# A two-layer decoder trunk: RMSNorm roots applied at PSUM evacuation, halves of x made block by block, layers unrolled

**Trace summary.** One profiled execution on the slowest core, in us unless ns is written; L12 is line 12 of the kernel. 1 busy time (PEld: TensorE's weight loads), 2 busy tenths in 40 slices (PEclk: granted clock), 3 DMA queues, 4 the chain that ended last, 5 costly groups with the idle time before them and its releaser, 6 DMA issues. The chain is left out here.

```text
span 2662.1 us, 39647 instructions
## 1 busy us (share of the span) xinstructions
PE 2494.7 (94%) x15322; PEld 2383.9 (90%) x15322; DVE 1102.4 (41%) x2091; ACT 573.7 (22%) x1281; POOL 869.5 (33%) x1344
## 2 busy tenths in 40 slices
PE   3999899989999999999869999899999999999998
PEld 2987878989999999999858778789899999999997
DVE  6636484252222222222366456744422222222224
ACT  4036444121000100001130363432111110001002
POOL 3322112343333333333233222123433333333331
PEclk8999999989999999999979999999999999999999
DMA  3200101111111111111121001010111111111111
GB/s 140 98 28 25 40 17 59 48 48 40 47 47 47 39 47 47 46 41 47 41 104 43 24 33 33 26 65 32 56 47 47 39 47 47 47 39 47 47 44 69
DMA packets 47214, 128.68 MB, mean 48 GB/s; under 512 B 4272, under 2 KB 21872, under 8 KB 46320
## 3 DMA queue, kind: packets, MB, share of 16 engines
q1 hardware_dynamic: 38192, 110.91, 12.1%
q10 hardware_dynamic: 8928, 16.55, 1.8%
HBM read 116.10 MB, written 13.37 MB: 49 GB/s over the span
## 5 line engine op out<-in xcount | busy, mean ns | idle before, releaser
L555 PE MATMUL acc<-h_hi,w_hi 128*128 128x384 f32 (+1 forms) x3360 | 1121.5, 334 | 55.3 <-POOL h_lo L513 30.0
L556 PE MATMUL acc<-h_lo,w_hi 128*128 128x384 f32 (+1 forms) x3360 | 1101.4, 328 | 0.0
L557 PE MATMUL acc<-h_hi,w_lo 128*128 128x384 f32 (+1 forms) x3360 | 1099.0, 327 | 0.0
L555 PEld LDWEIGHTS acc<-h_hi,w_hi 128*128 128x128 f32 x3360 | 644.6, 192 | 83.6 <-POOL h_lo L513 36.2
L556 PEld LDWEIGHTS acc<-h_lo,w_hi 128*128 128x128 f32 x3360 | 645.8, 192 | 0.6
L557 PEld LDWEIGHTS acc<-h_hi,w_lo 128*128 128x128 f32 x3360 | 644.6, 192 | 0.0
L487 POOL TENSOR_TENSOR w_hi<-w_raw,const 128x32 fp32r<-128x32 f32 x186 | 50.0, 269 | 1634.3 <-PE acc L557 1566.8
L495 POOL TENSOR_TENSOR w_lo<-w_raw,w_hi 128x256 fp32r<-128x256 f32 x744 | 544.6, 763 | 15.5
L1487 DVE TENSOR_TENSOR tmp_a<-silu_g,acc 128x384 f32<-128x384 f32 x132 | 68.8, 521 | 873.8 <-PE acc L557 873.8
L1502 DVE TENSOR_TENSOR x<-x,acc 128x384 f32<-128x384 f32 (+1 forms) x528 | 272.8, 520 | 203.6 <-PE acc L557 201.3
L555 PE MATMUL acc<-hid_hi,w_hi 128*128 128x384 f32 (+1 forms) x1056 | 342.4, 324 | 0.0
(11 more groups left out here) (187 smaller groups left out, 1772.0 us busy)
## 6 DMA issues: line engine op xcount, KB each, us to landing
w_raw<-units SPq DMA_DIRECT2D x186, 512.0 KB, 3.2
park<-x ACTq DMA_DIRECT2D x2, 2112.0 KB, 15.1
x<-park ACTq DMA_DIRECT2D x2, 2112.0 KB, 9.5
x<-x_t SPq DMA_DIRECT2D x2, 1536.0 KB, 8.8
y_t<-x SPq DMA_DIRECT2D x4, 768.0 KB, 3.5
rope<-tables SPq DMA_DIRECT2D x2, 1056.0 KB, 7.9
s<-state_in ACTq DMA_DIRECT2D x4, 512.0 KB, 4.8
state_s<-s SPq DMA_DIRECT2D x2, 1024.0 KB
```

Of the source, the lines that this page charges most:

```text
L555: nc.tensor.matmul(out, wh, hi, start=first, stop=False)
L556: nc.tensor.matmul(out, wh, lo, start=False, stop=False)
L557: return nc.tensor.matmul(out, wl, hi, start=False, stop=last)
```

**Starting point.**

| | before |
|---|---|
| time, median of 3 executions | 2664.55 us (2661.29 to 2670.7) |
| the profiled execution: its own time | 2663.93 us |
| its span in the profile | 2662.1 us |
| TensorE matmul busy | 2494.7 us (94%) |
| TensorE weight loads busy | 2383.9 us (90%) |
| VectorE busy | 1102.4 us (41%) |
| ScalarE busy | 573.7 us (22%) |
| GpSimd busy | 869.5 us (33%) |
| mean granted TensorE clock | 0.97 |

**Task.**

```python
def _rmsnorm(x, g):
    return x * lax.rsqrt(jnp.mean(x * x, axis=-1, keepdims=True) + NORM_EPS) * g

def _layer(x, ...):
    h = _rmsnorm(x, norm_attn)
    gq, gk, gv, ga, gg, sq, sk, sv = split(h @ w_in)
    o_gla = _rmsnorm(_gla(gq * 64**-0.5, gk, gv, gate(ga)), gla_norm) * silu(gg)
    o_swa = attend(_rope(sq), _rope(sk), sv)              # window 128, sinks
    x = x + concat([o_gla, o_swa]) @ w_o
    h = _rmsnorm(x, norm_ffn)
    return x + (silu(h @ w_gate) * (h @ w_up)) @ w_down   # inner width 2816

# two layers, then y = _rmsnorm(x, norm_final); states and caches are outputs too
```

**Modification.** The halves that the projections read are now those of x · gain, without the root. The root is one number per token, so it is multiplied in where PSUM is evacuated: into the rope tables for the SWA queries and keys, and on VectorE for all other projections, which ScalarE evacuated before; gate tiles of the feed-forward part are scaled ahead of the silu and again after it. The high half of a block is made by ScalarE and the low half by VectorE as soon as the block is final: after its last addition in the down-projection for the next layer, and in the output projection for the feed-forward part. GpSimd, not VectorE, adds the squares. The first two units of a layer (`U_SK`, `U_SV`) go to six banks of their own before the sums are asked for, and the feed-forward part uses six PSUM banks in place of three. Layers and the first and last feed-forward turns are unrolled, every layer has its own semaphores, and the barrier between layers and the separate block of the final norm are gone. The core of the diff:

```diff
@@ the order of the work, per layer @@
+def blocks(l, n):
+
+    if n == 1:
+        return [(k, tt) for k in range(KC) for tt in range(NTT)]
+    if l == 0:
+        return [(k, tt) for tt in range(NTT) for k in range(KC)]
+    return [(4 * j + d, tt) for j in range(2) for tt in range(NTT) for d in range(4)]
...
-        steps.extend(("square", n, tt, k) for k in ks)
-
-    def normed(n, tt, half=None):
-        return [("normed", n, tt, h) for h in range(2) if half is None or h == half]
...
-    squares(0, 0)
-    steps += [("stat", 0, 0)]
-    squares(0, 1)
-    steps += [("rstd", 0, 0), ("stat", 0, 1), ("rstd", 0, 1)] + normed(0, 0)
-    steps += [("z", U_SK, 0)] + normed(0, 1) + [("z", U_SK, 1)]
-    squares(0, 2)
...
+    def evacuated(tt):
+        return [("rstd", tt), ("scale_rope", tt), ("take", U_SK, tt), ("take", U_SV, tt)]
+
+    if l == 0:
+        steps += [("halves", 0), ("squares", 0, 0), ("halves", 1), ("halves", 2)]
+    z = [("z", u, tt) for tt in range(NTT) for u in (U_SK, U_SV)]
+    steps += z[:3] + [("stat", 0)] + z[3:5] + [("stat", 1), z[5], ("stat", 2)]
+    if l == 0:
+        steps += evacuated(0) + [("squares", 1, 0)] + evacuated(1) + [("squares", 2, 0)] + evacuated(2)
+    else:
+        steps += [("squares", 1, LATE)] + evacuated(0) + [("squares", 2, LATE)] + evacuated(1) + evacuated(2)
+    steps += [("turn_v", U_SV, 0), ("turn_v", U_SV, 1), ("park",)]
+
...
+            held = [("keep",)] if (u, tt) == (U_SQ + 1, NTT - 1) else []
...
-    k, u = KC - 1, U_FF - 1
-    steps += [("z", u, 0)]
-    squares(1, NTT - 1, [k - 1])
-    steps += [("take", u, 0)]
-    squares(1, 0, [k])
-    steps += [("z", u, 1), ("stat", 1, 0), ("rstd", 1, 0), ("take", u, 1)]
-    squares(1, 1, [k])
-    steps += [("z", u, 2)] + normed(1, 0, 0) + [("stat", 1, 1), ("take", u, 2)]
-    squares(1, 2, [k])
-
-    steps += [("sample_states",), ("stat", 1, 2), ("rstd", 1, 1)] + normed(1, 0, 1) + [("rstd", 1, 2)]
-    steps += normed(1, 1) + normed(1, 2) + [("sample_sum",)]
+            steps += project(U_WO + k, tt) + [("split_x", k, tt)]
+            if k == 1 and tt == 0:
+                steps.append(("sample_states",))
+            if k == 2 and tt == 0:
+                steps.append(("sample_sum",))
...
@@ PSUM banks @@
+    ff_acc = [acc[0][:], acc[1][:], acc[2][:], pair_a[:, 0:512], pair_a[:, 512:1024], single[:]]
+
+    stat_bank = [pair_b[:, 0:512], pair_b[:, 512:1024], pair_b[:, 0:512]]
...
@@ GpSimd: the sums of squares @@
+            def add(S, table, order, b):
+
+                if b in table:
+                    a, tt = table[b], b[2]
+                    pool.wait_ge(S.squares, order[b] + 1)
+                    if a > 0:
+                        pool.wait_ge(S.sq_added, a)
+                    nc.gpsimd.tensor_tensor(sums[tt][:, 0:width(tt)], sums[tt][:, 0:width(tt)],
+                                            sqr[:, a % SQR, 0:width(tt)], ALU.add).then_inc(S.sq_added, 1)
...
+                sums_of = L[l + 1] if l + 1 < DEPTH else F
+                for j in range(2):
+                    for tt in range(NTT):
+                        for d in range(4):
+                            add(sums_of, ADDED[l + 1], BLOCK[l + 1], (0, 4 * j + d, tt))
+                        if l + 1 < DEPTH and (j, tt) in ((0, NTT - 1), (1, 0)):
+                            pool.wait_ge(S.acc_full, ff_count(4 * NTT + 4 * NTT * (j + 1)))
+                            unit(l + 1, U_SK + j)
...
@@ TensorE @@
+            def summed(S, table, n, tt):
+
+                pe.wait_ge(set_up, 16)
+                pe.wait_ge(S.sq_added, table[(n, KC - 1, tt)] + 1)
+                if tt == 2:
+                    pe.wait_ge(S.rstd_ready, NTT * n + 1)
+                nc.tensor.matmul(stat_bank[tt][:, 0:width(tt)], c_("ones"), sums[tt][:, 0:width(tt)],
+                                 start=True, stop=True).then_inc(S.stat_full, 1)
...
+                    elif s[0] == "z" and s[1] < U_SQ:
+
+                        _, u, tt = s
+                        if tt == 0:
+                            pe.wait_ge(S.w_ready, u + 1)
+                        b = head_bank(u, tt)
+                        if l > 0:
+                            pe.wait_ge(L[l - 1].ff_free[b], 1 + FPAIRS * FF_TURNS)
+                        for k in range(KC):
+                            if u == U_SK:
+                                pe.wait_ge(S.h_ready, BLOCK[l][(0, k, tt)] + 1)
+                            last = passes(ff_acc[b][:, 0:width(tt)], slot(l, u), k, h_hi[:, k, cols(tt)],
+                                          h_lo[:, k, cols(tt)], k == 0, k == KC - 1)
+                        last.then_inc(S.head_full, 1)
                     elif s[0] == "z":
...
+                            if first and j == 0 and tt == 0:
+                                summed(S, ADDED[l], 1, 0)
+                                summed(S, ADDED[l], 1, 1)
+                            if first and j == 0 and tt == 1:
+                                summed(S, ADDED[l], 1, 2)
...
@@ ScalarE @@
+                def root(tt, n):
+                    w = width(tt)
+                    act.wait_ge(S.stat_full, NTT * n + tt + 1)
+                    link(nc.scalar.activation(sums[tt][:, 0:w], stat_bank[tt][:, 0:w], ACT.Ln, bias=c_("eps"),
+                                              scale=1.0 / D_MODEL))
+                    nc.scalar.activation(sums[tt][:, 0:w], sums[tt][:, 0:w], ACT.Exp,
+                                         scale=-0.5).then_inc(S.rstd_ready, 1)
...
+                    if s[0] == "halves":
+                        _, tt = s
+                        for k in range(KC):
+                            act.wait_ge(x_in[tt + 1 if tt > 0 else 2 * k // KC], 16)
+                            if tt == 0 and k == 0:
+                                act.wait_ge(S.par_loaded, 16)
+                            nc.scalar.activation(h_hi[:, k, cols(tt)], x[:, k, cols(tt)], ACT.Identity,
+                                                 scale=p_("g_attn", k)).then_inc(S.x_high, 1)
...
+                    elif s[0] == "keep":
+                        act.wait_ge(S.parked, 16)
+                        act.wait_ge(S.rstd_ready, NTT)
+                        for tt in range(NTT):
+                            last = nc.scalar.activation(kept[:, cols(tt)], sums[tt][:, 0:width(tt)], ACT.Copy)
+                        last.then_inc(S.row_kept, 1)
...
+                    elif s[0] == "split_x":
+                        _, k, tt = s
+                        if k == 0 and tt == 0:
+                            nc.scalar.preload_act_table_set(LN_EXP)
+                            act.wait_ge(S.state_stored, 16 * GH)
+                            act.wait_ge(S.o_ready, KC * NTT)
+                        left(act, S, GROUP[("z", U_WO + k, tt)])
+                        nc.scalar.activation(f_hi[:, k, cols(tt)], x[:, k, cols(tt)], ACT.Identity,
+                                             scale=p_("g_ffn", k)).then_inc(S.x_high, 1)
+                        square(S, ADDED[l].get((1, k, tt)), k, tt)
                     elif s[0] == "park":
...
+                for n, (_, k, tt) in enumerate(ORDER[l + 1][0:NBLOCKS]):
+                    block_left(n)
+                    if l + 1 < DEPTH:
+                        nc.scalar.activation(h_hi[:, k, cols(tt)], x[:, k, cols(tt)], ACT.Identity,
+                                             scale=p_("g_attn", k)).then_inc(L[l + 1].x_high, 1)
+                        if k < LATE:
+                            square(L[l + 1], ADDED[l + 1].get((0, k, tt)), k, tt)
+                        elif (k, tt) == (KC - 1, 1):
+                            for kk in range(LATE, KC):
+                                square(L[l + 1], ADDED[l + 1][(0, kk, 0)], kk, 0)
...
@@ VectorE @@
-                        for k in range(k0, k1 + 1):
-                            if k < k1:
-                                if KC * m + k >= 4:
-
-                                    split_in(dve, m + (k - 4) // KC, (k - 4) % KC)
-                                if n == 0 and tt == 2 and k == 2:
-                                    dve.wait_ge(roped, 1)
-                                nc.vector.scalar_tensor_tensor(
-                                    tmp_n[:, k % 4, 0:w], x[:, k, cols(tt)], p_(gain, k), rstds[:, tt, 0:w],
-                                    ALU.mult, ALU.mult).then_inc(hf_made, 1)
-                            if k > k0 and k - 1 in DVE_LOWS:
-                                dve.wait_ge(hi_made, KC * m + k)
-                                nc.vector.tensor_tensor(h_lo[:, k - 1, cols(tt)], tmp_n[:, (k - 1) % 4, 0:w],
-                                                        h_hi[:, k - 1, cols(tt)].bitcast(f32),
-                                                        ALU.subtract).then_inc(h_ready, 1)
...
+                def low(dst, k, tt, gain):
+
+                    hi, lo = dst
```

(152 more changed lines are left out.)

1131 lines of the change are left out of this document (558 added, 573 removed).

**Forecast.** TensorE was taken to set the time almost everywhere. Gains of 36 (boundary), 15 (start), 12 (norms) and 6 us (tail) sum to 69; less 5 us a layer for evacuations and 1 us in the last pass, net 58: 2606 us, 2582 to 2634.

**After the run.** The kernel now needs 3.0% less time.

The changed kernel takes 2589.1 us (median of 4 executions, 2587.97 to 2592.46), the kernel before beside it 2665.88 us (2661.29 to 2670.7): a ratio of 0.9701, 95% interval 0.9682 to 0.972, 76.8 us less. The profiled execution took 2587.97 us, its span is 2585.9 us.

The account below looks back on a forecast made before the run.

Parts of the forecast that it names:

- Boundary: Between the layers: 46.6 us lost; about 10 us stay for late GpSimd sums and evacuations behind the roots; gain 36 us.
- Start: First 60 us: 49 us lost; x, the weights and 21 GpSimd additions (24 us) remain; gain 15 us.
- Tail: The kernel's tail of 22.10 us loses its 24 one-block sums; gain 6 us.
- Feed-forward norms: Norm of the feed-forward part, 8.5 us lost in each layer; gain 6 us each, 12 us.
- The price: 39 evacuations a layer move to VectorE, 20 us, into stretches where TensorE already waits 17 us; charged 5 us a layer.
- The strongest other side: Gate blocks: VectorE multiplies add 6.2 us a pass; half stopping TensorE costs 68 us, about 2675 us; slower given 0.05.

**Why the prediction was right.**

**The outcome and its cause.** The forecast was 2606 us, 2582 to 2634; 2589.1 us were measured, 76.8 us less than before where 58 were forecast. The main cause is that TensorE's first projections at each norm no longer wait for sums and roots: between the layers the time from the first addition of the last feed-forward pass to the first query fell from 102.6 to 66.2 us, and when the halves there were made to wait for the roots again, layers unrolled and the root applied at the evacuation as changed, it rose to 81.7 us and the kernel took 2605.37 us. That is 16.9 us more than the 2588.45 us that it took on the same chip with halves that are made as late but wait for no root. The same wait put back at the feed-forward norms alone cost 7.0 and 8.7 us in the two layers (2605.39 us). Together the waits for the roots are 31.2 of the 91.2 us that the stretches with the norms gained; the rest came from the parts named below, and what the start and the tail gained was read from the trace alone.

**Where the mechanism was misread.** The prediction had the boundary's gain come from halves that need no root and are made early, during the last down-projection. The first half of that was right, the second was not: with the halves made only after the last addition, but without a wait for a root, the kernel took 2588.45 us and the stretch 64.9 us, no longer than with early halves. What counts is that the halves need no root, because then the projections run while sums and roots are made behind them. Early halves saved TensorE a wait of 4.2 us for halves and cost it one of 7.0 us for a weight split on GpSimd, whose late squares came later; without that second wait they might have paid, which no run tried. Two further parts were not in the prediction. Working ahead of the boundary on squares, weight loads and splits was worth up to 11.0 us (that much came back when these were held until the last addition). And halves are made in two steps in place of three: with three put back at the feed-forward norm 10.6 and 12.7 us came back in the two layers, more than the 6.8 and 4.9 us of the gain that were left to explain there, so these are upper values. Of the boundary's 36.4 us, 10.0 were not taken apart; there the trace of before shows TensorE waiting 7.1 and 6.4 us for single halves, so the third step is the likely owner, but no run tried it there.

**The terms.** Boundary: 36 us forecast, 36.4 measured, the right sum for partly other reasons, so the closeness is partly luck. About 10 us were forecast to stay there, for late sums on GpSimd and evacuations behind the roots; what TensorE waits for is a weight split on GpSimd, 7.0 us, held up by four late square additions that took 4.84 us together, and the evacuation of a value tile, 2.8 us. Start: 15 forecast, 19.7 measured; GpSimd's additions were to hold it up, and TensorE's longest waits there are for weight splits (16.2 us, against 2.9 us for the sums). Tail: 6 forecast, without a working, and 7.8 measured; of the 48 matmul records of its one-block sums 42 are gone. Feed-forward norms: 12 forecast, 27.3 measured, about 24 without the matmuls that moved across the cut, the term that missed by most. Its price, a loss of 8.5 us a layer, came from a stretch of 25 us of the kernel before in which 101 matmul records counted 0.163 us each. But 43 of those were small products of the sample states (32 x 128), busy for 2.29 us together and not for 7.0, and the stretch ended at 560 us, while the granted clock was still 0.50 from there to 565 us and TensorE waited another 1.01 us for a half. From the first addition of the output projection to that of the down-projection TensorE idled 9.1 us of 155.45 before, at a granted clock of 0.95, and 1.5 us of 141.66 after, at 0.98.

**The price.** The prediction charged 10 us for 39 evacuations a layer that move to VectorE. With these evacuations back on ScalarE, a constant in the place of the root, the span fell by 10.9 us, so the charge was near. By the cuts alone attention and GLA became 15.6 us longer (720.8 to 736.4 us, and 720.7 us with ScalarE evacuating); about 3 us of that are the output projection matmuls that moved across the cut. The price shows in two of TensorE's waits: for `gsq` of ScalarE 13.9 us before, 18.4 after and 14.4 with ScalarE evacuating, for `dprob` of VectorE 5.8, 9.3 and 5.8. The Trainium skill, "ScalarE: Activation LUTs", section "Step-by-step: what each stage is for", says that the scale an activation applies is an immediate or one number per partition; here a root belongs to a token, and tokens lie along the free dimension, so by that rule ScalarE could not have applied it on the way. No run here shows it: ScalarE made these copies with a constant, and none tried a root there.

**The strongest other side.** Two more VectorE products for each gate block were to cost 68 us if half of their time stopped TensorE in every pass. VectorE's busy time in ten passes rose from 197.30 to 270.00 us, and TensorE's stretch went from 697.28 to 696.95 us, busy throughout: there was room, and none of it showed. The prediction gave six banks in place of three as the reason; no run took them back, so that stays argued.

**What to carry to other kernels.**

Where a per-row factor of a norm commutes with the matmul behind it, move it behind the matmul: the gain is first of all the dependency, and the busy time of other engines may rise while the kernel gets faster (VectorE did 115 us more here). Ask then which engine has to apply the factor, and whether in that stage it is the one that others wait for: further products on VectorE cost nothing in the feed-forward loop and about 11 us in attention and GLA. Before cutting blocks finer to start earlier, try them late: here the order of making bought nothing on balance once the dependency was gone, because the wait that it saved came back behind GpSimd. And before two stretches are compared by their length, compare their matmul counts: a cut at one engine's event can shift against another engine's work.

**What the runs showed of the hardware.**

- A wait of TensorE cost more than its length, by the granted clock that followed it: at the boundary it was 0.78 before the change, 0.95 after it, 0.83 with the wait for the roots put back, and 0.80 with the second layer's work held back as well; 331 or 332 recorded matmuls were busy for 66.96, 56.44, 61.79 and 62.90 us. TensorE's first matmuls of the changed kernel, of 384 columns and behind a wait of 14.04 us, started 0.32 us apart, at 1.2 GHz, and later ones 0.17 to 0.18 us apart, at 2.4 GHz. Not every wait did this: behind the 1.65 us at 428.64 us they started 0.17 to 0.18 us apart at once. Lines of the timeline at the start:

```profile
14.53 0.52 PE L622 MATMUL acc<-h_lo,w_hi 128*128 128x384 f32 x1
14.85 0.52 PE L623 MATMUL acc<-h_hi,w_lo 128*128 128x384 f32 x1
...
18.30 0.34 PE L621 MATMUL acc<-h_hi,w_hi 128*128 128x384 f32 x1
18.48 0.34 PE L622 MATMUL acc<-h_lo,w_hi 128*128 128x384 f32 x1
```

- The addition of squares of 384 columns took 695 ns on VectorE before the change (mean of 56) and 1045 ns on GpSimd after it (mean of 70), 1.5 times as long; VectorE's median was 558 ns, and against that it is 1.9 times. The Trainium skill, "GPSIMD Engine Reference", section "4.1 Engine selection", calls GpSimd about twice as slow for operations with two inputs; the trace agrees against VectorE's median, and by the two means the ratio is smaller.
